# A mixture-of-experts kernel: the expert loop from split, rounded matmuls on the full array to plain f32 matmuls on column tiles

**Trace summary.** The page is one execution under the profiler, slowest core; times in us unless marked ns, Lnnn a source line. Parts: engine busy times, 40 slices in busy tenths (PEclk is TensorE's granted clock), DMA queues, the critical chain, the costliest instruction groups (busy, mean ns, idle before and its releaser), DMA issues.

```text
span 1381.4 us, 18686 instructions
## 1 busy us (share of the span) xinstructions
PE 1329.4 (96%) x6451; PEld 868.0 (63%) x6451; DVE 1136.8 (82%) x1112; ACT 897.5 (65%) x816; POOL 239.6 (17%) x160
## 2 busy tenths in 40 slices
PE   7998986999999999999999999999999999999995
PEld 5785454666666666666666666666666666666663
DVE  6265246999899989999999999999999999999995
ACT  5142115777777777777777777777777777777774
POOL 2100001111111111111111111111111111111110
PEclk9999986999999999999999999999999999999998
DMA  7005643999999999999999999999999999999984
GB/s 250 1 1 219 240 162 141 356 375 376 376 383 376 377 382 371 376 376 377 377 375 375 378 378 372 374 378 382 371 374 379 379 371 375 377 377 373 382 296 138
DMA packets 121344, 452.24 MB, mean 327 GB/s; under 512 B 6725, under 2 KB 9594, under 8 KB 121322
## 3 DMA queue, kind: packets, MB, share of 16 engines
q1 hardware_dynamic: 113802, 425.80, 81.2%
q0 software_dynamic: 6464, 21.96, 6.7%
q10 hardware_dynamic: 1056, 4.19, 0.8%
HBM read 434.22 MB, written 17.71 MB: 327 GB/s over the span
## 4 chain that ended last, share of the span: by engine, by line
PE 94%; DVE 2%; DMA 2%; ACT 1%; issue 1%; ACTq 0%; SPq 0%; POOL 0%; POOLq 0%; DVEq 0%
PE bank L1237 52%; PE bank L1245 26%; PE bank L1163 4%; PE bank L1009 3%; PE bank L1077 2%; PE bank L1029 2%; PE bank L1223 1%; PE bank L1036 1%; DMA wout<-in_w_out 1%; PE bank L1111 0%; PE bank L1102 0%; PE bank L1112 0%; DMA sums<-y_both,to_row 0%; ACT high_of L603 0%; DVE ring L723 0%
## 5 line engine op out<-in xcount | busy, mean ns | idle before, releaser
L826 DVE TENSOR_TENSOR ring_low<-ring,high_of 128x2048 fp32r<-128x2048 f32 x388 | 868.0, 2286 | 61.2 <-ACT high_of L603 61.2
L603 ACT ACTIVATE high_of<-ring 128x2048 fp32r<-128x2048 f32 x388 | 713.4, 1915 | 0.0
L1237 PE MATMUL bank<-high_of,x_split 128*80 128x512 f32 x2080 | 526.5, 395 | 0.0
L1237 PEld LDWEIGHTS bank<-high_of,x_split 128*80 128x80 f32 x2080 | 304.2, 149 | 162.0 <-issue 1.7
L1245 PE MATMUL bank<-ring_low,x_split 128*80 128x512 f32 x1040 | 284.9, 396 | 0.0
L499 POOL TENSOR_TENSOR pace<-steps 1x1 f32<-1x1 f32 x67 | 84.4, 1260 | 1086.1 <-ACT y_both L671 550.7
L1237 PE MATMUL bank<-high_of,act_split 128*80 128x512 f32 x1024 | 258.7, 395 | 0.0
L1237 PEld LDWEIGHTS bank<-high_of,act_split 128*80 128x80 f32 x1024 | 149.1, 148 | 91.8 <-issue 12.9
L1245 PEld LDWEIGHTS bank<-ring_low,x_split 128*80 128x80 f32 x1040 | 152.0, 149 | 81.3 <-issue 0.7
L671 ACT ACTIVATE y_both<-bank,gate_c 80x512 f32<-80x512 f32 x64 | 40.3, 680 | 163.8 <-PE bank L1245 163.8
L1245 PE MATMUL bank<-ring_low,act_split 128*80 128x512 f32 x512 | 139.2, 394 | 0.0
(11 more groups left out here) (183 smaller groups left out, 691.3 us busy)
## 6 DMA issues: line engine op xcount, KB each, us to landing
ring<-in_w_gate SPq DMA_DIRECT2D x66, 2048.0 KB, 10.6
ring<-in_w_up SPq DMA_DIRECT2D x64, 2048.0 KB, 10.7
ring<-in_w_down SPq DMA_DIRECT2D x64, 2048.0 KB, 9.8
ring<-in_w_in SPq DMA_DIRECT2D x2, 2048.0 KB, 17.0
wout<-in_w_out SPq DMA_DIRECT2D x2, 2048.0 KB, 12.1
bias_use<-bias_rows SPq DMA_DIRECT2D x196, 3.0 KB
hx<-in_x SPq DMA_DIRECT2D x4, 512.0 KB, 4.1
sums<-hx ACTq DMA_DIRECT2D x1, 2048.0 KB, 6.7
```

Of the source, the lines that this page charges most:

```text
L603: s.activation(half_unit(high_of[buffer], p), half_unit(ring[ring_of[u]], p), ACT.Copy).then_inc(high_set, 1)
L826: v.tensor_tensor(half_unit(ring_low[at], p), half_unit(ring[at], p), half_unit(high_of[buffer], p), ALU.subtract).then_inc(low_set, 1)
L1237: mm(bank[first_bank + h][0:CAP, :], x[:, k0 + k, :], wh[:, k, h * COLS:(h + 1) * COLS], start=first and k == 0 and x is high, stop=False)
```

**Timings so far.**

| | before |
|---|---|
| median of three runs | 1384.34 us |
| the profiled execution, its time and its span | 1383.21 us, 1381.4 us |
| TensorE matmul busy | 1329.4 us (96%), 6451 instructions |
| TensorE weight loads busy | 868.0 us (63%) |
| VectorE busy | 1136.8 us (82%) |
| ScalarE busy | 897.5 us (65%) |
| GpSimd busy | 239.6 us (17%) |
| DMA | 452.24 MB, mean 327 GB/s over the span |
| the chain that ended last | TensorE 94%, of it lines 1237 and 1245 (the units) 78%; the load of the output weights 1% |

**Task.**

```python
    u = rms_norm(h, norm_mix_g[l])
    proj = jnp.matmul(u, w_in[l]) + b_in[l]
    a = window_attention(q, k, v, attn_sinks[l])
    pm = multiscale_pool(p_in, w_pool[l], pool_scale[l])
    h = h + jnp.matmul(jnp.concatenate([a, pm], axis=-1), w_out[l])
    f = rms_norm(h, norm_ffn_g[l])
    # moe_ffn(f, ...):
    logits = jnp.matmul(h, w_router) + b_router
    top_logit, top_idx = lax.top_k(logits, 4)
    gates = jax.nn.softmax(top_logit, axis=-1)
    # for each expert e, xb = the rows of the tokens that chose it:
    gate = jnp.minimum(xb @ w_gate[e] + b_gate[e], 7.0)
    up = jnp.clip(xb @ w_up[e] + b_up[e], -7.0, 7.0)
    glu = gate * jax.nn.sigmoid(1.702 * gate)
    y = ((up + 1.0) * glu) @ w_down[e] + b_down[e]
    # y times its gate is added to the token's row; the output is the final rms_norm
```

**Modification.** The expert loop no longer splits the weights and activations. Each 128 rows of weight are now multiplied in plain f32 by two tiles of 64 array columns, which give the first 64 slots the two halves of the 1024 outputs, and by four tiles of 32 array columns, which give the other 16 slots (padded to 32) the four quarters. The results lie in part rows: 128 partitions of 512 values, and 128 partitions of 256. Bias, activation, the transposes of the activations and the scatter follow that layout; the scatter is two indirect DMAs of 128 rows, half rows and quarter rows, where empty slots go to spare rows. Ahead of the loop the output weights are loaded earlier and into other tiles, attention's value matmuls take 512 columns at once, the output projection begins with parts of the first and last token tiles, the residual and normed rows are stored tile by tile from the SP queue, and the units GATE_0, DOWN_0 and DOWN_1 of the first expert are loaded later.

```diff
-CAP = 80
+MAIN, SIDE = 64, 16
+CAP = MAIN + SIDE
+PAD = MAIN + 32
+PAIR, QUARTER = D // 2, D // 4
...
-        sums = nc.dram_tensor("sums", (SEQ + CAP, D), F32).ap()
-
-        bias_rows = nc.dram_tensor("bias_rows", (NE + 1, 6, 3, COLS), BF16).ap()
+        sums = nc.dram_tensor("sums", (SEQ + PAD, D), F32).ap()
+        sums_halves = sums.rearrange("t (h n) -> (t h) n", h=2)
+        sums_quarters = sums.rearrange("t (j n) -> (t j) n", j=4)
...
-        y_rows = [y_both[:, i * D:(i + 1) * D] for i in range(2)]
+        y_main, y_side = ([y_both[:, o:o + PAIR + QUARTER][:, a:b] for o in (0, PAIR + QUARTER)]
+                          for a, b in ((0, PAIR), (PAIR, PAIR + QUARTER)))
...
+            sp.wait_ge(proj, 2)
+            sp.wait_ge(split_low, 2)
+            sp.dma_start(wout[0], w_out[:, :, 0:COLS]).then_inc(wout_in[0], 16)
+            sp.wait_ge(proj, 6)
+            sp.dma_start(wout[1], w_out[:, :, COLS:2 * COLS]).then_inc(wout_in[1], 16)
...
+            for t in range(NT):
+                sp.wait_ge(h_set, t + 1)
+                sp.dma_start(sums[t * P:(t + 1) * P, :], hx[:, t, :]).then_inc(sums_set, 16)
+                sp.wait_ge(h_rows_set, t + 1)
+                sp.dma_start(normed_rows[t * P:(t + 1) * P, :], normed[:, t, :]).then_inc(normed_stored, 16)
+            load(0, GATE_0)
...
-                        g.indirect_dma_start(out=sums, out_offset=bass.IndirectOffsetOnAxis(
-                                                 ap=to_row[0:CAP, j:j + 1], axis=0),
-                                             in_=y_rows[j % 2], in_offset=None,
+                        g.indirect_dma_start(out=sums_halves, out_offset=bass.IndirectOffsetOnAxis(
+                                                 ap=to_row[:, j, 0:1], axis=0),
+                                             in_=y_main[j % 2], in_offset=None,
+                                             compute_op=ALU.add).then_inc(sums_landed, 16)
+                        g.indirect_dma_start(out=sums_quarters, out_offset=bass.IndirectOffsetOnAxis(
+                                                 ap=to_row[:, j, 1:2], axis=0),
+                                             in_=y_side[j % 2], in_offset=None,
                                              compute_op=ALU.add).then_inc(sums_landed, 16)
...
-            def high_part(u, S, landed, buffer, used=None):
-
-                act.wait_ge(weights_in[u], landed * 16)
-                for p in range(2):
-                    act.wait_ge(high_used, S * 2 + (p + 1) if used is None else used)
-                    s.activation(half_unit(high_of[buffer], p), half_unit(ring[ring_of[u]], p), ACT.Copy
-                                 ).then_inc(high_set, 1)
...
-                        high_part(UP_0, T, A + 1, 0)
-
                         act.wait_ge(unit_done, T)
-                        for h in range(2):
-                            s.activation(glu_t[:, h * COLS:(h + 1) * COLS], bank[h][0:CAP, :], ACT.Gelu_apprx_sigmoid
-                                         ).then_inc(glu_set, 1)
-                        x_high_out((r * (NE + 1) + b * UNROLL + (j + 1)) * 2, (j + 1) % 2)
-                        high_part(UP_1, T + 1, A + 1, 1)
-                        high_part(GATE_0, T + 2, G, 2)
-                        high_part(DOWN_0, T + 3, A + 1, 0)
-                        act_high_out(0)
-                        high_part(DOWN_1, T + 4, A + 1, 1)
-                        act_high_out(1)
-                        high_part(GATE_1, T + 5, G, 2)
+                        for bank_of, dst in ((bank[0][:], glu_of[0]), (bank[1][:, 0:QUARTER], glu_of[1])):
+                            s.activation(dst, bank_of, ACT.Gelu_apprx_sigmoid).then_inc(glu_set, 1)
+                        x_out((r * (NE + 1) + b * UNROLL + (j + 1)) * 2, (j + 1) % 2)
+
+                        act.wait_ge(act_T, A * 2 + 1)
+                        s.activation(actT[:, :, 0:MAIN].rearrange("p (h c) n -> p c h n", h=2),
+                                     bank[6][:].rearrange("p (c h n) -> p c h n", c=4, h=2), ACT.Copy
+                                     ).then_inc(act_main_set, 1)
...
+                        s.activation(y_main[j % 2], bank[4][:], ACT.Copy, scale=gate_c[:, j, 0:1]).then_inc(y_scaled, 1)
+                        s.activation(y_side[j % 2], bank[5][:, 0:QUARTER], ACT.Copy, scale=gate_c[:, j, 1:2]
+                                     ).then_inc(y_scaled, 1)
...
-            def low_part(u, S, buffer, pieces=(0, 1)):
-
-                for p in pieces:
-                    dve.wait_ge(high_set, S * 2 + (p + 1))
-                    at = ring_of[u]
-                    v.tensor_tensor(half_unit(ring_low[at], p), half_unit(ring[at], p), half_unit(high_of[buffer], p),
-                                    ALU.subtract).then_inc(low_set, 1)
...
+                        dve.wait_ge(act_T, A * 2 + 2)
+                        v.tensor_copy(actT[:, :, MAIN:PAD].rearrange("p (j c) n -> p c j n", j=4),
+                                      bank[7][:, 0:2 * P].rearrange("p (c j n) -> p c j n", c=2, j=4)
+                                      ).then_inc(act_side_set, 1)
...
-            def attend(m, g):
-
-                pe.wait_ge(probsT_set[g], 2 * m + 2)
-                for c in range(HALF):
-                    dst = bank[7][64 * g:64 * g + 64, c * P:(c + 1) * P]
-                    mm(dst, v_prev[0:PREV, m, 64 * g:64 * g + 64], probsT_prev[g][:, c, :], start=True, stop=False)
-                    i = mm(dst, v_own[:, m, 64 * g:64 * g + 64], probsT_own[g][:, c, :], start=False, stop=True)
-                return i
+            def attend(m):
+
+                for part in range(2):
+                    for g in range(2):
+                        dst = bank[7][64 * g:64 * g + 64, :]
+                        if part == 0:
+                            pe.wait_ge(probsT_set[g], 2 * m + 2)
+                            mm(dst, v_prev[0:PREV, m, 64 * g:64 * g + 64], probsT_prev[g], start=True, stop=False)
+                        else:
+                            mm(dst, v_own[:, m, 64 * g:64 * g + 64], probsT_own[g], start=False, stop=True
+                               ).then_inc(attended, 1)
...
-                for t in range(NT):
-                    i = mm(bank[5][0:CAP, 0:6], hot[:, t, :], place_in[:, t, :],
-                           start=t == 0, stop=t == NT - 1)
+                for s in range(2):
+                    for t in range(NT):
+                        i = mm(bank[5][:, QUARTER + 6 * s:QUARTER + 6 * s + 6], hot[:, t, s * P:(s + 1) * P],
+                               place_in[:, t, :], start=t == 0, stop=t == NT - 1)
...
-            def bias(q, kind, strips, first_bank, start=True):
-
-                for h, g in enumerate(strips):
-                    rows = slice(32 * g, 32 * g + 3)
-                    mm(bank[first_bank + h][0:CAP, :], ones[rows, 0:CAP], bias_use[rows, q, kind, :], start=start,
-                       stop=False)
-
-            def unit(u, S, buffer, parts, first_bank, first=False, ahead_of_last_low=None):
-
-                high, low = parts
-                wh = high_of[buffer][:].rearrange("p (k n) -> p k n", k=KU)
-                wl = ring_low[ring_of[u]][:].rearrange("p (k n) -> p k n", k=KU)
+            def bias(q, which):
+
+
+                for m, start in which:
+                    mm(bank[BANK_OF[m]][:], ones_main[32 * m:32 * m + 6, :], bias_main[32 * m:32 * m + 6, q, :],
+                       start=start, stop=False)
+                for m, start in which:
+                    mm(bank[BANK_OF[m] + 1][:, 0:QUARTER], ones_side[32 * m:32 * m + 12, :],
+                       bias_side[32 * m:32 * m + 12, q, :], start=start, stop=False)
+
+            GATE, DOWN, UP = range(3)
+            BANK_OF = (0, 4, 2)
+
+            def unit(u, landed, cols, first=False, ahead_of_last=None):
+
+
+                w = unit_tile(u)
+                main, side = bank[2 * (0, 1, 2)[u // 2]], bank[2 * (0, 1, 2)[u // 2] + 1]
                 k0 = (u % 2) * KU
-                for p in (0, 1):
-                    pe.wait_ge(high_set, S * 2 + (p + 1))
-                    for k in (2 * p, 2 * p + 1):
-                        for x in (high, low):
-                            for h in range(2):
-                                mm(bank[first_bank + h][0:CAP, :], x[:, k0 + k, :], wh[:, k, h * COLS:(h + 1) * COLS],
-                                   start=first and k == 0 and x is high, stop=False)
-
-                    if p and ahead_of_last_low:
-                        ahead_of_last_low()
-                    pe.wait_ge(low_set, S * 2 + (p + 1))
-                    for k in (2 * p, 2 * p + 1):
-                        for h in range(2):
-                            i = mm(bank[first_bank + h][0:CAP, :], high[:, k0 + k, :], wl[:, k, h * COLS:(h + 1) * COLS],
-                                   start=False, stop=u % 2 == 1 and k == KU - 1)
-                            if k == 2 * p and h == 0:
-
```

(192 more changed lines are left out.)

198 lines of the change are left out of this document (82 added, 116 removed).

**Forecast.** TensorE was taken to bound the expert loop, with the DMA close behind: 1384 us before, plus 90 for 32 experts 2.8 us longer each, minus 35 (25 saved ahead, 10 hidden), about 1439. Predicted 1440 us, range 1335 to 1540.

**Outcome.** The edit cost 16.3% of the run time.

The changed kernel takes 1608.6 us (median of four runs, 1606.65 to 1610.16) against 1383.65 us before: a ratio of 1.163 (95% interval 1.161 to 1.164), 225 us slower. The forecast was 1440 us, at most 1540.

What follows compares the result with a forecast made beforehand.

Steps and rivals of the forecast that it cites:

- The direction: Whole kernel: slower than before, chance 0.57; faster 0.40, same 0.03.
- The streaming of f32 on column tiles: Expert loop: column tiles run side by side, so 128 weight rows cost 1.29 us in place of 1.40.
- The change of tile shape: Expert loop: 48 shape changes per expert at 0.10 us each, 4.8 us, making an expert 38.0 us.
- About 10 us of the changes will hide: Expert loop: about 10 us of the cost of the tile-shape changes would not show in the kernel time.
- 25 us saved ahead of the loop: Ahead of the loop: early output-weight load, merged attention matmuls and no first split save some 25 us.
- The other side: Expert loop: shape changes cost nearly nothing, DMA sets about 34.4 us per expert, kernel 1335 us; faster given 0.40.
- Freeing VectorE and ScalarE: Expert loop: the splitting taken off ScalarE and VectorE costs nothing now, TensorE having no idle time.

Runs made afterwards that it cites:

- the body of 1,760: Changed kernel with side matmuls as two 64-column tiles instead of four of 32, half the side outputs left out, order still alternating: 1361.86 us, ratio 0.984.

**Why the prediction was wrong.**

The direction held, and the size did not: 1440 us forecast, at most 1540, against 1608.6. The main cause of the loss is that the array changes its tile shape eight times in every unit of weights, between 64-column and 32-column tiles, at about 0.145 us a change; the second is that TensorE's loop body became too long to stay loaded. Of the 169 us by which the forecast missed, this second cause, which I had put at nothing, is the largest part (83 us), and the price of a change of shape, taken as 0.10 us, the next (70 us).

- **The streaming of f32 on column tiles: right.** I took it that two tiles of 64 array columns run side by side, and four of 32, so that 128 rows of weight cost 0.86 + 0.43 = 1.29 us where six rounded matmuls cost 1.40. With the side matmuls put on 64-column tiles as well (and half of the side outputs left out), the chain shows just 0.86 and 0.43 us, and that kernel takes 1361.86 us, 1.6% less than before. With four tiles of 32 in grouped order, the 32-column work of a unit took 1.86 us, which is 4 x 0.43 us and one change of shape.
- **The change of tile shape: the mechanism right, the size too small.** I estimated 0.10 us for one of the 48 changes per expert, from one gap between two rows. The groups took 1.01 and 0.57 us, which is 0.145 us per change: 24 x 1.58 = 37.9 us per expert for the weights, with 2.3 us of transposes, places and bias 40.2 us, against 35.2 before. Over 194 units the changes cost 194 x 8 x 0.145 = 225 us, and the missed 0.045 us of each is 70 us. With the same matmuls in grouped order, two changes per unit instead of eight, the kernel took 1444.6 us, 164 us less. The Trainium skill, page "TensorEngine Tiling (Array Packing)", section "Tiling Modes", says that changing the tiling mode drains TensorE, and that moving to another tile of the same mode does not. This case's traces agree with both halves: 0.145 us a change, and nothing where groups of one shape alternate (0.86 and 0.43 us in turn). The gap I had read, 0.32 us between the starts of the last 64-column matmul (97.73) and the first full one (98.05) in attention before the change, stood in front of that first matmul only, and its own row was longer too, 0.50 us where the next one has 0.39:

```profile
98.38 0.39 PE L1036 MATMUL bank<-high_of,ring_low 128*128 128x512 f32 x1
```

From 97.73 to 98.38 there are 0.65 us where one step of either kind at its usual pace, 0.22 + 0.23 = 0.45, would do: 0.20 us for that change and not 0.10. I left the second half out. It is a change from 64 columns to full width and to the rounded format, though, and so not the one that the loop makes.

- **The loop turn: missed altogether.** The unit has 24 instructions (matmul passes and weight loads) per 128 rows of weight instead of 12, and with the rest the loop body of four experts grew from about 1,360 to about 2,530. At each of seven turns TensorE stood still for about 4.9 and 4.3 us, 64 us in all, with one instruction packet in each of the two waits looked at, and worked at a granted clock below 1.00 between and behind them (0.61 over the 14 us around one turn). The longer rows there account for the rest, to within a few us. With TensorE's loop rolled to two experts a turn and nothing else changed the kernel took 1525.9 us, 83 us less, the instruction queue fell from 101 packets to 12, and there was no stall at any of twice as many turns. The Trainium skill, page "Runtime: NRT & Kernel Launch", section "Instruction fetch mechanics", states an instruction memory of 2,048 instructions for TensorE, refilled in blocks of 16 KiB or 256 instructions, and a stall where a taken branch leads out of the current window of two pages. The trace agrees on the blocks, as 1.65 MB in 101 packets is 16 KB each, and on the stall, but not on the window of two pages: the bodies of 1,360 and about 1,265 are longer than two such blocks and did not stall. The limit itself lies here between 1,360 and 1,760 matmuls and weight loads per body, waits and register instructions not counted; the body of 1,760 still stalled 3.4 us a turn.
- **"About 10 us of the changes will hide": wrong.** Nothing hid where the chain was read. Both groups show the full price each time.
- **25 us saved ahead of the loop: too much.** The earlier load of the output weights took away a wait of 14.55 us and the first unit of the loop started 14.2 us earlier (209.03 for 223.25). The rest brought nothing net on the chain: from the start of the output projection to the first unit it took 90.7 us before and 90.6 us after. The splitting of the first unit is gone, but a wait of 3.87 us for the gather and transposes of 1.34 us now stand there.
- **The sum.** 1440 + 70 for the size of a change + 83 for the turns + 10 that did not hide + 11 ahead of the loop = 1614 us, for 1608.6 measured.
- **The other side, "1335 us if changes of shape cost nearly nothing, with the DMA setting the loop at 34.4 us an expert": not the case, and somewhat too low.** With two changes per unit and the short loop body the kernel takes 1359.6 us. TensorE, at about 5.44 us a unit or 6 x 5.44 + 2.3 = 34.9 us an expert, is still the one without idle time there, at 382 GB/s and a DMA share of 1.03. How much further the DMA would go is not settled: the kernel with one shape ran faster between its turns, but with the stalls it took 35.1 us an expert too.

Freeing VectorE and ScalarE (1136.8 to 269.0 and 897.5 to 182.5 us busy) gave nothing in itself, as forecast: before the change TensorE was already busy for all of 1000 us of the loop.

**What to carry to other kernels.**

When work is packed onto column tiles, count the changes of tile shape as well as the columns: run all matmuls of one shape over as many weight parts as possible before going to the next (0.145 us a change here, as much as a third of one 0.43 us pass). Splitting matmuls into tiles and f32 passes multiplies instructions, so look at the length of the rolled loop body too; regular dips of all engines with instruction packets that do not stop after the first turn are its mark here, and rolling TensorE's loop tighter, the others left as they are, cured it. And do not read the price of a transition from one gap between two rows: compare whole groups from start to start, as 1.01 us with a change against 0.86 us without, and for the very change that the new kernel will make.

**What the runs showed of the hardware that was not expected.**

- Four column tiles of 32 and two of 64, each fed its own f32 data, stream in full overlap: 0.43 us for 256 columns and 0.86 us for 512, two passes each, with the weight loads hidden. In grouped order four such groups took 1.86 and 3.58 us, each with one change of shape in it.
- A matmul in alternating banks with alternating stationary operands costs nothing extra if the shape stays (0.86 and 0.43 us in turn); the change of shape costs the same, about 0.145 us, from 64 to 32 columns, back, and from full width to 64.
- The stall at a turn of a loop body that is too long was 3.3 to 5.7 us, though the one instruction packet in each of the two waits looked at was only 16 KB; two stalls followed each other in the kernels with a body of 2,530 matmuls and weight loads, one in that with 1,760. The packets between the turns, 9 in 159 us, cost nothing.
- A single stall of 3.38 us was followed by a lower granted clock: 0.58 over the next 4 us, with a first group of 1.90 us. In the changed kernel the clock was 0.50 from the end of the first stall (733.3) to 742, and 1.00 again from 745.
